# Joining the experts' outputs in couples of matmuls inside the gate and up products

### Which function is being tuned?

```python
def hierarchical_moe(h, w_gr, b_gr, w_er, b_er, w_gate, w_up, w_down):
    ...
    xb = t[buf_tok].reshape(n_blocks, MOE_BLOCK, d)

    def expert_block(args):
        xblk, e = args
        hid = jax.nn.silu(xblk @ w_gate[e]) * (xblk @ w_up[e])
        return hid @ w_down[e]

    yb = lax.map(expert_block, (xb, blk_expert)).reshape(n_buf, d)
    out = jnp.zeros((n_tok, d), jnp.float32).at[buf_tok].add(yb.astype(jnp.float32) * buf_w[:, None])
    return out.astype(h.dtype).reshape(b, s, d)
```

### Which lines change?

The couples of the pair before are put inside the products: after every second step q of gate (and after its end) one couple of s=0, after every second step of up (and after its end) one couple of s=1. Their outputs alternate between two PSUM banks (`j_ps`, the second being the bank of the hidden transposes) in place of eight outputs spread over seven banks; a couple waits until the add of the couple two before it is done. VectorE makes all eight adds ahead of the product for hid, and makes S ahead of taking the turned X. The last pair's eight couples, and those of further pairs, use the same two banks. The down product has no couples in it and follows the hidden transposes at once.

```diff
-        spare = k.banks(ctx, 1, "ex_jp")[0]
-        beside = ((*xt_ps, h_ps, spare), (g_ps, u_ps, spare, y_ps[1]))
-        alone = ((*xt_ps, h_ps, spare), (g_ps, u_ps, *y_ps))
+        j_ps = [k.banks(ctx, 1, "ex_jp")[0], h_ps]
...
-        def place(pe, p, s, banks):
-            pe.wait_ge(y_lo, p * 2 + (s + 1))
-            if s == 0:
+        def place(pe, p, s, t):
+            if t == 0:
+                pe.wait_ge(y_lo, p * 2 + (s + 1))
+            if s == 0 and t == 0:
                 pe.wait_ge(s_ready, p + 1)
-            if not isinstance(p, int) or p >= 1 or s:
-                pe.wait_ge(j_taken, p * 8 + s * 4)
-            for t in range(NT):
-                for n, y in enumerate((Yhi, Ylo)):
-                    ins = pe.matmul(banks[s][t][:], S[:, t * P:(t + 1) * P], y[:, s * 512:(s + 1) * 512], start=(n == 0), stop=(n == 1))
-                ins.then_inc(j_done, 1)
-
-        def product(pe, ps, b, slots, counts):
+            u = 4 * s + t
+            if not isinstance(p, int) or p * 8 + u >= 2:
+                pe.wait_ge(j_taken, p * 8 + (u - 1))
+            out = j_ps[t % 2]
+            pe.matmul(out[:], S[:, t * P:(t + 1) * P], Yhi[:, s * 512:(s + 1) * 512], start=True, stop=False)
+            pe.matmul(out[:], S[:, t * P:(t + 1) * P], Ylo[:, s * 512:(s + 1) * 512], start=False, stop=True).then_inc(j_done, 1)
+
+        def product(pe, ps, b, slots, counts, places):
             for e in range(GR):
                 pe.wait_ge(loaded[slots[e]], counts[e])
             for q in range(KD):
                 for e in range(GR):
                     ins = pe.matmul(ps[part[e], :], XT[b][:, q, part[e]], row_view(slots[e], KD)[:, q, :], start=(q == 0), stop=(q == KD - 1))
+                if q % 2 and q < KD - 1 and places is not None:
+                    place(pe, *places, q // 2)
             return ins
...
-            product(pe, g_ps, b, *at(0)).then_inc(g_ready, 1)
+            product(pe, g_ps, b, *at(0), places).then_inc(g_ready, 1)
+            if places is not None:
+                place(pe, *places, NT - 1)
...
-            product(pe, u_ps, b, *at(1)).then_inc(u_ready, 1)
-
-        def turn_hidden(pe, p):
+            product(pe, u_ps, b, *at(1), places).then_inc(u_ready, 1)
+            if places is not None:
+                place(pe, *places, NT - 1)
...
         def seat_tokens(v, p, column):
+            v.wait_ge(u_ready, p + 1)
...
-                    gate(pe, p, p % 2, at)
-                    if p >= 1:
-                        place(pe, p - 1, 0, beside)
-                    up(pe, p, p % 2, at)
-                    if p >= 1:
-                        pe.wait_ge(j_taken, 8 * p - 4)
+                    gate(pe, p, p % 2, at, (p - 1, 0) if p >= 1 else None)
+                    up(pe, p, p % 2, at, (p - 1, 1) if p >= 1 else None)
                     if p + 1 < PAIRS:
                         turn_x(pe, p + 1, (p + 1) % 2, (p + 1) // 2)
-                    turn_hidden(pe, p)
-                    if p >= 1:
-                        place(pe, p - 1, 1, beside)
                     down(pe, p, p % 2, at)
...
                 for p in range(PAIRS):
                     if p >= 1:
-                        add(v, p - 1, 0, beside)
+                        add(v, p - 1)
                     make_hid(v, p)
+                    seat_tokens(v, p, token[:, p:p + 1])
                     if p + 1 < PAIRS:
                         take_x(v, p + 1, (p + 1) % 2)
-                    if p >= 1:
-                        add(v, p - 1, 1, beside)
-                    seat_tokens(v, p, token[:, p:p + 1])
                     weigh_lo(v, p, share[:, p:p + 1])
```

More of the change, by code:

```diff
@@ L1903, in product, with gate @@
                     ins = pe.matmul(ps[part[e], :], XT[b][:, q, part[e]], row_view(slots[e], KD)[:, q, :], start=(q == 0), stop=(q == KD - 1))
+                if q % 2 and q < KD - 1 and places is not None:
+                    place(pe, *places, q // 2)
             return ins
-        def gate(pe, p, b, at):
+        def gate(pe, p, b, at, places=None):
             pe.wait_ge(xt_taken, p + 1)
@@ L1909, in gate, with up, down @@
                 pe.wait_ge(silu_done, p)
-            product(pe, g_ps, b, *at(0)).then_inc(g_ready, 1)
-        def up(pe, p, b, at):
+            product(pe, g_ps, b, *at(0), places).then_inc(g_ready, 1)
+            if places is not None:
+                place(pe, *places, NT - 1)
+        def up(pe, p, b, at, places=None):
             if not isinstance(p, int) or p >= 1:
                 pe.wait_ge(hid_ready, p)
-            product(pe, u_ps, b, *at(1)).then_inc(u_ready, 1)
-        def turn_hidden(pe, p):
+            product(pe, u_ps, b, *at(1), places).then_inc(u_ready, 1)
+            if places is not None:
+                place(pe, *places, NT - 1)
+        def down(pe, p, b, at):
+            slots, counts = at(2)
             pe.wait_ge(hid_ready, p + 1)
+            if not isinstance(p, int) or p >= 1:
+                pe.wait_ge(j_taken, p * 8)
             for q in range(HT):
@@ L1921, in turn_hidden @@
             ins.then_inc(h_turned, 1)
-        def down(pe, p, b, at):
-            slots, counts = at(2)
             if not isinstance(p, int) or p >= 1:
@@ L1930, in down @@
             for s in range(2):
-                if s and (not isinstance(p, int) or p >= 1):
-                    pe.wait_ge(j_taken, p * 8)
                 for q in range(HT):
@@ L1963, in weigh_lo, with add @@
                 v.scalar_tensor_tensor(Ylo[:, at], y_ps[s][:], column, Yhi[:, at].bitcast(F32), ALU.mult, ALU.subtract).then_inc(y_lo, 1)
[L1965 to L1969, removed]
+        def add(v, p):
+            for s in range(2):
+                for t in range(NT):
+                    x = k.x[:, t, s * 512:(s + 1) * 512]
+                    v.wait_ge(j_done, p * 8 + (4 * s + t + 1))
+                    v.tensor_tensor(x, x, j_ps[t % 2][:], ALU.add).then_inc(j_taken, 1)
         def silu(a, p):
@@ L2042, in _, with place_all @@
                     at = lambda kind, p=p: main_slots(p, kind)
-                    gate(pe, p, p % 2, at)
-                    if p >= 1:
-                        place(pe, p - 1, 0, beside)
-                    up(pe, p, p % 2, at)
-                    if p >= 1:
-                        pe.wait_ge(j_taken, 8 * p - 4)
+                    gate(pe, p, p % 2, at, (p - 1, 0) if p >= 1 else None)
+                    up(pe, p, p % 2, at, (p - 1, 1) if p >= 1 else None)
                     if p + 1 < PAIRS:
                         turn_x(pe, p + 1, (p + 1) % 2, (p + 1) // 2)
-                    turn_hidden(pe, p)
-                    if p >= 1:
-                        place(pe, p - 1, 1, beside)
                     down(pe, p, p % 2, at)
-                def place_alone(p):
+                def place_all(p):
                     for s in range(2):
-                        place(pe, p, s, alone)
-                place_alone(PAIRS - 1)
+                        for t in range(NT):
+                            place(pe, p, s, t)
+                place_all(PAIRS - 1)
                 def body(j, b, i):
@@ L2064, in body @@
                     at = lambda kind: extra_slots(j, kind)
-                    pe.wait_ge(j_taken, n * 8)
                     turn_x(pe, n, b, i + PAIRS // 2)
@@ L2068, in body @@
                     up(pe, n, b, at)
-                    turn_hidden(pe, n)
                     down(pe, n, b, at)
-                    place_alone(n)
+                    place_all(n)
                 further(pe, body)
@@ L2108, in _ @@
                         ropes[n].angles(v)
-                for s in range(2):
-                    add(v, PAIRS - 1, s, alone)
+                add(v, PAIRS - 1)
                 def body(j, b, i):
@@ L2118, in body @@
                     weigh_lo(v, n, x_share[:])
-                    for s in range(2):
-                        add(v, n, s, alone)
+                    add(v, n)
                 further(v, body)
```

### Where does the old version spend its time?

The page is one execution under the profiler, slowest core; times in us unless marked ns, Lnnn a source line. Parts: engine busy times, 40 slices in busy tenths (PEclk is TensorE's granted clock), DMA queues, the critical chain, the costliest instruction groups (busy, mean ns, idle before and its releaser), DMA issues. The chain is left out here.

```text
span 3375.6 us, 50502 instructions
## 1 busy us (share of the span) xinstructions
PE 3132.6 (93%) x19855; PEld 2286.7 (68%) x19855; DVE 1843.4 (55%) x3043; ACT 1236.1 (37%) x2115; POOL 331.7 (10%) x334
## 2 busy tenths in 40 slices
PE   7999999999789989999999698898999899989999
PEld 6777888878634433333443485788998685879997
DVE  6873566763433343323332466658883367569873
ACT  4673667762200000000000434435442325435442
POOL 0000322210000000000000000121220000302210
PEclk9999999999889999999999799899999998899999
DMA  5332222234679999999999320023333320023432
GB/s 136 86 82 82 72 67 76 69 88 144 250 307 430 430 429 430 430 430 430 429 430 426 103 82 13 5 77 88 113 109 111 79 65 10 6 88 101 113 108 92
DMA packets 354652, 600.36 MB, mean 178 GB/s; under 512 B 70224, under 2 KB 304496, under 8 KB 329712
## 3 DMA queue, kind: packets, MB, share of 16 engines
q1 hardware_dynamic: 349088, 590.53, 47.8%
q0 software_dynamic: 4608, 4.21, 0.4%
q10 hardware_dynamic: 720, 2.36, 0.2%
HBM read 599.14 MB, written 4.19 MB: 179 GB/s over the span
## 5 line engine op out<-in xcount | busy, mean ns | idle before, releaser
L1903 PE MATMUL ex_gp<-ex_W,ex_XT 128*64 128x512 f32 x1024 | 239.6, 622 | 47.6 <-DMA ex_W<-in_w_expert_gate_dram 46.2
L1903 PE MATMUL ex_up<-ex_W,ex_XT 128*64 128x512 f32 x1024 | 226.7, 595 | 14.2 <-DMA ex_W<-in_w_expert_up_dram 14.2
L1935 PE MATMUL ex_yp<-ex_W,ex_hT 128*64 128x512 f32 x1024 | 226.8, 595 | 0.8 <-ACT ex_hT L1981 0.8
L1903 PEld LDWEIGHTS ex_gp<-ex_W,ex_XT 128*64 128x64 f32 x1024 | 85.8, 143 | 199.6 <-issue 197.9
L279 DVE TENSOR_TENSOR b_lo<-b_raw,b_hi 128x1024 fp32r<-128x1024 f32 (+1 forms) x121 | 147.8, 1228 | 109.5 <-ACT b_hi L270 109.2
L328 PE MATMUL ff_bk<-ff_hc_p,f_hi 128*128 128x256 f32 x704 | 197.4, 280 | 10.3 <-DVE f_lo L3688 5.0
L329 PE MATMUL ff_bk<-ff_hc_p,f_hi 128*128 128x256 f32 x704 | 196.3, 279 | 0.0
L330 PE MATMUL ff_bk<-ff_hc_p,f_lo 128*128 128x256 f32 x704 | 196.2, 279 | 0.0
L1903 PEld LDWEIGHTS ex_up<-ex_W,ex_XT 128*64 128x64 f32 x1024 | 78.1, 137 | 147.9 <-issue 147.9
L1969 DVE TENSOR_TENSOR x_res<-x_res,ex_xtp 128x512 f32<-128x512 f32 x64 | 41.1, 683 | 233.9 <-PE ex_xtp L1895 233.9
L270 ACT ACTIVATE b_hi<-b_raw 128x1024 fp32r<-128x1024 f32 (+1 forms) x121 | 125.6, 1049 | 117.7 <-PE mg_bk L330 51.8
(11 more groups left out here) (696 smaller groups left out, 8547.7 us busy)
## 6 DMA issues: line engine op xcount, KB each, us to landing
ex_W<-in_w_expert_gate_dram SPq DMA_DIRECT2D x64, 2048.0 KB, 37.0
ex_W<-in_w_expert_up_dram SPq DMA_DIRECT2D x64, 2048.0 KB, 36.5
ex_W<-in_w_expert_down_dram SPq DMA_DIRECT2D x64, 2048.0 KB, 37.5
b_raw<-in_w_in_dram SPq DMA_DIRECT2D x88, 512.0 KB, 3.8
f_raw<-in_w_gate_up_dram SPq DMA_DIRECT2D x66, 512.0 KB, 4.7
f_raw<-in_w_down_dram SPq DMA_DIRECT2D x44, 512.0 KB, 3.7
gw_raw<-in_w_gate_up_dram SPq DMA_DIRECT2D x22, 512.0 KB, 3.8
m_raw<-in_w_in_dram SPq DMA_DIRECT2D x20, 512.0 KB, 4.0
```

The lines of the kernel that those rows point to most:

```text
L1903: ins = pe.matmul(ps[part[e], :], XT[b][:, q, part[e]], row_view(slots[e], KD)[:, q, :], start=(q == 0), stop=(q == KD - 1))
L1935: ins = pe.matmul(y_ps[s][part[e], :], hT[:, q, part[e]], row_view(slots[e], HT)[:, q, s * 512:(s + 1) * 512], start=(q == 0), stop=(q == ...
```

### How fast was the old version?

| | |
|---|---|
| time, median of 3 | 3377.76 us (3377.39 to 3386.53) |
| profiled execution: its time, its span | 3377.39 us, 3375.6 us |
| busy: PE, DVE, ACT | 93%, 55%, 37% of the span |
| HBM read over the span | 599.14 MB |
| expert weights: loads, size, issue to landing | 3 x 64, 2048 KB each, 36.5 to 37.5 us |
| what the DMA moved in the slices of the expert stage | 430 GB/s |
| granted clock of TensorE, 1200 to 1400 us | 0.98 |
| PE busy, 1200 to 1400 us | 182.92 of 200.00 us |

### Faster or slower?

The kernel now needs 1.7% more time.

The changed kernel takes 3435.74 us (median of 4, 3433.52 to 3447.89) beside 3380.95 us of the kernel before (median of 4). The ratio is 1.0168, 95% interval 1.0138 to 1.0198: slower, by 55 us. The profiled executions took 3429.39 and 3377.39 us, 52 us apart.

The account below looks back on a forecast made before the run. Expert-weight loads were taken to bound the kernel at 29.3 us a pair; TensorE's 27.5 + 2.95 = 30.4 us added 36 us in 31 pairs, the last join 1 us: 3415, trimmed to 3410 us, range 3381 to 3430.

Parts of the forecast that it names:

- TensorE takes over from the DMA: In the expert pairs, TensorE at 30.4 us a pair was to overtake the weight loads, 1.15 us too long.
- A couple of matmuls to S, standing alone between expert matmuls, costs 0.66 us: In gate and up, a couple standing alone was to take 0.66 us, entering and leaving costing about 0.2 us.
- the forecast 2.55: In gate and up, seven lone couples were to take 4.6 us where one block of 2.1 us lay: +2.55 us.
- +0.4 us between up and down, from 3.42 to 3.85 us: Between up and down, hid's product behind the eighth couple's add and ScalarE's uncovered hT copy were to add 0.4 us.
- TensorE needs 27.5 us a pair before the change: In the expert pairs, TensorE was taken to need about 27.5 of every 29.3 us, leaving 1.8 us to grow.
- The pace before is 29.3 us in all pairs: In the expert pairs, six loads of 2048 KB at 430 GB/s were taken to set 29.3 us a pair.
- the forecast 36 in 31: Over 31 expert pairs, 1.15 us too long in each was to add 36 us.
- The adds hold the couples up only at the end: At the last join, two banks instead of eight were to add an estimated 1 us.
- The last trim: On the whole time, possible overlap of part of the switching price was to bring 3415 us to 3410.
- The forecast's way to no change: Switch price in the pairs hidden or half as large, TensorE under 29.3 us, time 3378 us; chance within 0.3%: 0.22.

### Why was the prediction wrong: right on who takes over, but it missed what VectorE does in two pairs?

The main cause of the 55 us is that TensorE, which before the change waited for weights, now sets the pace of the 31 pairs with couples, at 30.10 us where the pairs took 28.96 on average. A pair that waits for no weights grew from 26.39 to 30.10 us, by 3.71. The largest part is the price of turning between the matmuls with expert weights and those with S, the matrix that puts rows back at their tokens: six more places at 0.355 us are 2.1 us. The new waits behind up, for VectorE's product of the hidden rows (hid) and for ScalarE's copy of them turned (hT), 0.48 + 0.78 us, are 1.3 more. By this estimate neither part alone reaches over the 2.57 us between 26.39 and 28.96; together they do. The share of the turns and of the wait for hid was tested; the wait for hT, 0.78 us, was in no run taken away, so its share is read from the trace alone.

Standing the same couples two by two, with the same banks and waits, brought a pair to 28.81 us and the time to 3394.8 us, from 3435.7: 41 of the 55 us, of which the trace puts 2 to the pairs with the angles. About 13 us of the loss come from elsewhere: two pairs in which VectorE makes rotary angles, and the couples' adds wait behind them.

Point by point:

- **TensorE takes over from the DMA.** Forecast, and right. The waits for weights (59 us from 1000 to 1840 us) fell to none, and a load landed 12.5 us after its issue instead of 37.0.
- **A couple of matmuls to S, standing alone between expert matmuls, costs 0.66 us.** Too low: 0.81 us. The forecast took entering (0.11) and leaving (0.10) from a block of four, but not that the first matmul to S also starts 0.15 us late. In gate, three further places made 9.03 into 10.11 us, 0.36 a place; with gate alone changed it was 1.05 us for three; halving the places gave 0.355 back. The seven lone couples cost 7 x 0.81 = 5.7 us, not 4.6, while the block they replace cost 9.03 - 6.89 = 2.14 us: +3.5 us against the forecast 2.55.
- **+0.4 us between up and down, from 3.42 to 3.85 us.** Near: it became 3.63 us, +0.2. Moving the eighth couple into up took the wait for hid away and made a pair 0.41 us shorter.
- **TensorE needs 27.5 us a pair before the change.** Too high by 1.1. It was 29.3 us, the time of six loads, less 1.8 us, the waits from 900 to 1780 us spread over 30 pairs. But that window holds 29 pairs, and only 21 of them began with a wait for weights; the others waited for nothing. And behind some of the waits TensorE ran at the lower clock, so time that looked like work was a price of waiting. Pairs 1 to 6 show the need directly: 26.39 us. This error and that of the couple nearly cancel: a pair of 30.4 us was forecast, 30.10 measured, and that they lie so close is luck.
- **The pace before is 29.3 us in all pairs.** Not so: the first six pairs run at 26.39, at which they use 12.58 MB / 26.39 us = 477 GB/s where the DMA moves 430, so they live on the ring's filled slots; the rest run at 29.60, all together at 28.96. The steady loss is 34.3 us in 30 pairs, beside the forecast 36 in 31; here too two errors cancel.
- **The adds hold the couples up only at the end.** This is the step that put the time outside the range. The forecast saw two banks for the outputs in place of eight, charged 1 us for the join of the last pair, and put the adds' hold on the couples inside the pairs at nothing. In the last join they cost nothing: from the start of the last down to the last add's end it is 14.4 us in both kernels. But twice VectorE is busy for 9 us with the angles, the third couple of gate then waits 4.25 and 4.60 us for a bank, and with the slower matmuls that follow the two pairs are 13.1 us longer. The kernel with only gate's couples moved, which kept four banks, had the same block beside its gate and no such wait, so it takes the two banks too. With the angles moved to where VectorE was idle, 10.2 of these went away in the trace and 8.1 in the median times, which gave 3427.6 us, inside the forecast range of 3381 to 3430.
- **The last trim, from the sum of 3415 down to 3410, for an overlap of the switching price,** had no row behind it, and went the wrong way.

The forecast's way to no change, that a smaller price leaves TensorE under the pace of the loads, is what happens with a smaller dose: with only gate's couples moved, TensorE's pair is 27.44 us, and the time does not change (ratio 1.0007, 0.9995 to 1.0018).

Why a turn costs this was not tried apart. In the trace the expert matmuls use 128*64 of the array, those to S and the turning of X 128*128. The first load of S begins with its matmul (both at 1301.97 us), and so does the first load on the way back (both at 1302.64 us), while the second load of S begins 0.23 us ahead of its own, and the first of the turning of X, which follows S in the same shape, 0.23 us ahead too (1304.85 and 1305.08 us). So in these rows a load has no lead where the shape changes. The Trainium skill, "TensorE: Matmul & The Clock Gate", Part 2, says that TensorE pulls a weight load ahead of running matmuls where the row groups do not conflict or where it goes to the background buffer. The second load here agrees with that, the first shows no such lead; why, and how much of the price hangs on it, is open.

The rest of the program varies too: from the last pair's down to the end of the span it was 1515.4 us before, 1517.4 after and 1521.0 to 1525.9 in the experiments, nearly all of it in code that none of them changes. So small gains are read here from the pairs, and from medians only with that in mind.

### What carries over to other kernels?

A matmul put between others costs its own time plus a turn in and out; count the turns, take their price from a place where one stands in the trace, in full from the last matmul of one kind to the first that is again in step, and compare it with the slack of the engine, taken from stretches that wait for nothing. When buffers for an engine's output are made fewer, look for the longest block of other work that stands ahead of its reader anywhere in the stage, not only at the reader's usual distance. A stage that starts with a filled ring has two paces: sum over its items rather than multiply the steady one. Once the engine sets the pace, each us on an item is paid in every item: 1.29 us off a pair gave back 41 us, while 1.05 us more cost nothing where the engine still waited for weights.

### What did the runs show of the hardware?

After a wait of 4.25 us TensorE's next eight matmuls took 3.19 us in place of 1.94. The rows of windows, before the stall's end and after it (busy us of PE, PEld, DVE, ACT and POOL, granted clock, DMA share, GB/s):

```profile
1216.69:1222.80 6.11, 1.94 (x9) 0.48 (x8) 5.51 (x12) 0.00 (x0) 0.00 (x0) 1.00 1.01 432
1222.88:1227.02 4.14, 4.14 (x11) 1.15 (x11) 1.23 (x2) 0.00 (x0) 0.00 (x0) 0.59 0.23 99
```

A clock of 0.59 in 4.14 us means that most of it ran at the lower level, 1.2 GHz, and the end at 2.4 GHz. The kernel before shows the same behind a wait of 2.23 us for weights:

```profile
1276.05:1280.00 3.95, 3.95 (x12) 1.50 (x14) 0.00 (x0) 0.00 (x0) 0.00 (x0) 0.57 1.04 444
1280.00:1284.84 4.84, 4.84 (x25) 1.72 (x21) 0.00 (x0) 0.00 (x0) 0.00 (x0) 1.00 1.01 427
```

There it cost gate 1.7 us (8.79 in place of 7.09 us) but its pair took 29.42 us, like its neighbours (29.45 and 29.38), as the weights set the pace; where TensorE sets it, the same kind of loss is paid in full, 5.92 us for a wait of 4.25. Behind the wait of 1.19 us in the run with the angles moved, the next eight matmuls took the usual 1.94 us. It does not follow each wait: before the change 16 gates began behind a wait of 1.99 to 2.43 us, and seven of them took 8.7 to 8.8 us, the other nine 7.09, among them one behind 2.35 us (pair 24, from 1631.92 us). So the length of the wait alone does not decide. The Trainium skill, "TensorE: Matmul & The Clock Gate", Part 1, describes this: an idle engine falls to 1.2 GHz, and activity brings 2.4 GHz back; the traces here agree, with 0.59 and 0.57 behind the two waits above and 1.00 later.
